# Pooling mixer of a decoder trunk: band products from fp32 to two fp32r products, the mixer's scale folded into the maps, norm sums by two additions

**Trace summary.** One profiled execution on the slowest core, in us unless ns is written; L12 is line 12 of the kernel. 1 busy time (PEld: TensorE's weight loads), 2 busy tenths in 40 slices (PEclk: granted clock), 3 DMA queues, 4 the chain that ended last, 5 costly groups with the idle time before them and its releaser, 6 DMA issues.

```text
span 2025.1 us, 30656 instructions
## 1 busy us (share of the span) xinstructions
PE 1998.7 (99%) x12536; PEld 1958.3 (97%) x12536; DVE 925.3 (46%) x1629; ACT 537.1 (27%) x961; POOL 45.6 (2%) x88
## 2 busy tenths in 40 slices
PE   7999999999999999999999999999999999999999
PEld 7997879999999999999999999999999999999998
DVE  5457765483333333343333588633333333333433
ACT  5323342242212121213121333412121221212131
POOL 0210001100000000000000000000000000000000
PEclk9999999999999999999999998999999999999999
DMA  6510102221111011111111110121111110111102
GB/s 212 159 39 22 32 32 83 75 61 42 43 42 62 21 62 36 46 56 43 46 41 42 42 42 5 44 61 43 42 41 41 41 54 29 62 32 50 57 26 86
DMA packets 132321, 106.43 MB, mean 53 GB/s; under 512 B 4755, under 2 KB 126903, under 8 KB 132224
## 3 DMA queue, kind: packets, MB, share of 16 engines
q1 hardware_dynamic: 126784, 90.52, 14.6%
q0 software_dynamic: 5216, 14.78, 2.4%
q10 hardware_dynamic: 248, 0.09, 0.0%
HBM read 94.64 MB, written 10.49 MB: 52 GB/s over the span
## 4 chain that ended last, share of the span: by engine, by line
PE 95%; DVE 3%; ACT 1%; issue 1%; DMA 0%; SPq 0%; DVEq 0%; ACTq 0%
PE out L548 30%; PE out L550 29%; PE out L549 29%; PE out L1015 1%; PE turned L809 1%; PE turned L792 1%; PE scores L758 1%; PE scores L663 0%; PE turned L630 0%; ACT scores_sb L1298 0%; PE turned L610 0%; DVE norm_sum L1497 0%; DVE w_lo L1488 0%; DVE scores_sb L1731 0%; DVE conv_y L1784 0%
## 5 line engine op out<-in xcount | busy, mean ns | idle before, releaser
L548 PE MATMUL out<-act_hi,w_hi 128*128 128x352 f32 (+1 forms) x2160 | 714.2, 331 | 4.9 <-DVE act_lo L1520 4.0
L550 PE MATMUL out<-act_hi,w_lo 128*128 128x352 f32 (+1 forms) x2160 | 703.0, 325 | 0.0
L549 PE MATMUL out<-act_lo,w_hi 128*128 128x352 f32 (+1 forms) x2160 | 701.0, 325 | 0.0
L548 PE MATMUL out<-hid_hi,w_hi 128*128 128x352 f32 (+1 forms) x1536 | 501.3, 326 | 0.0
L550 PE MATMUL out<-hid_hi,w_lo 128*128 128x352 f32 (+1 forms) x1536 | 499.7, 325 | 0.0
L549 PE MATMUL out<-hid_lo,w_hi 128*128 128x352 f32 (+1 forms) x1536 | 497.7, 324 | 0.0
L548 PEld LDWEIGHTS out<-act_hi,w_hi 128*128 128x128 f32 x2160 | 408.3, 189 | 13.3 <-issue 12.0
L549 PEld LDWEIGHTS out<-act_lo,w_hi 128*128 128x128 f32 x2160 | 408.7, 189 | 1.0 <-issue 0.2
L550 PEld LDWEIGHTS out<-act_hi,w_lo 128*128 128x128 f32 x2160 | 408.0, 189 | 0.0
L1841 DVE TENSOR_TENSOR residual<-out,residual 128x352 f32<-128x352 f32 (+1 forms) x408 | 213.1, 526 | 399.1 <-PE out L550 398.8
L1076 ACT ACTIVATE w_hi<-raw 128x1024 fp32r<-128x1024 f32 x156 | 161.1, 1052 | 639.3 <-PE out L550 639.2
(11 more groups left out here) (204 smaller groups left out, 902.2 us busy)
## 6 DMA issues: line engine op xcount, KB each, us to landing
raw<-in_w_up SPq DMA_DIRECT2D x64, 512.0 KB, 4.1
raw<-in_w_down SPq DMA_DIRECT2D x64, 512.0 KB, 3.4
raw<-in_w_in_even SPq DMA_DIRECT2D x18, 512.0 KB, 3.8
x_rows<-in_x_prompt SPq DMA_DIRECT2D x8, 512.0 KB, 6.9
raw<-in_w_out_even SPq DMA_DIRECT2D x8, 512.0 KB, 3.4
out_y_prompt<-y_rows SPq DMA_DIRECT2D x8, 512.0 KB, 2.9
x_spill<-residual POOLq DMA_DIRECT2D x2, 1408.0 KB, 6.4
x_again<-x_spill POOLq DMA_DIRECT2D x16, 176.0 KB, 2.6
```

Source lines behind the costliest of these rows:

```text
L548: nc.tensor.matmul(out, lhs[0], rhs[0], start=first, stop=False)
L549: nc.tensor.matmul(out, lhs[0], rhs[1], start=False, stop=False)
L550: return nc.tensor.matmul(out, lhs[1], rhs[0], start=False, stop=last)
```

**Starting point.**

- time, median of 3 runs: 2029.13 us (2026.97 to 2029.85)
- the profiled execution: 2026.93 us, its span 2025.1 us
- PE busy: 1998.7 us (99%)
- DVE busy: 925.3 us (46%)
- ACT busy: 537.1 us (27%)

**Reference program.**

```python
h = rmsnorm(x, norm_mix[1])
# 4 groups of 256 channels, trailing windows 2, 4, 8, 16
dlt = pooled - h                       # pooled: mean of the last w rows of h in each group
y = jnp.einsum('btgc,gce->btge', dlt, w_pool)   # one 256x256 map for each group
x = x + y * pool_scale                 # a scale for each channel
x = x + sqrelu_mlp(rmsnorm(x, norm_mlp[1]), w_up[1], w_down[1])
```

**Modification.**

- `z` is split as it leaves PSUM: ACT writes `z_hi` with the token's factor as scale (`split_map_hi`), DVE writes `z_lo` as factor times PSUM less `z_hi` (`split_map_lo`) and frees the bank. The state rows are split in the same way (`split_states_lo`). `band` is fp32r and not split. Each band product becomes two fp32r matmuls.
- The mixer's scale goes into the columns of `w_pool` in `raw` (`scale_pool_w`, two DVE instructions of 1024 elements), before anything reads them; `add_windows` becomes one plain addition of 512 elements for each half. One more DMA brings the scale, broadcast to all partitions, right behind that of the bands.
- `norm_reduce` adds chunks 0, 1 to 2, 3 (704 elements), then the two halves (352), in place of one reduction over four strided chunks.
- ACT's copy of the state rows moves ahead by one tile (behind tile 0's split).

```diff
@@ window_tile
-                        own = z[0:n, i % 3, P * c:P * (c + 1)]
-                        terms = [(own, band[0:n, P * gi:P * gi + n_own], 0, n_own, True)]
+                        terms = [((z_hi[0:n, i % 3, ch], z_lo[0:n, i % 3, ch]), band[0:n, P * gi:P * gi + n_own],
+                                  0, n_own, True)]
...
-                            ins_ = nc.tensor.matmul(out[:, at_ + o:at_ + o + width], tokens, b, start=first, stop=last)
+                            to = out[:, at_ + o:at_ + o + width]
+                            nc.tensor.matmul(to, tokens[0], b, start=first, stop=False)
+                            ins_ = nc.tensor.matmul(to, tokens[1], b, start=False, stop=last)
@@ map_pool_state
-                pe.wait_ge(raw_in[i], 16 * ((W_POOL + i) // 2 + 1))
+                pe.wait_ge(pool_w_scaled, i + 1)
@@ scalar
+            def split_map_hi(i):
+                n = TILES[i][1] - TILES[i][0]
+                act.wait_ge(norm_rs_done, (3, 4, 5)[i // 3] + 1)
+                for half_ in range(2):
+                    m = map_output(i, half_)
+                    act.wait_ge(out_ready, m + 1)
+                    if i >= 3:
+                        act.wait_ge(out_ready, window_output(i - 2, half_) + 1)
+                    nc.scalar.activation(z_hi[0:n, i % 3, 512 * half_:512 * (half_ + 1)], out_bank[m % 4][0:n, :],
+                                         ACT.Copy, scale=rs_rows[0:n, i:i + 1]).then_inc(z_split, 1)
             for i in range(9):
-                act.wait_ge(out_ready, map_output(i, 1) + 1)
+                split_map_hi(i)
...
-                if i == 1:
-                    act.wait_ge(out_ready, M_POOL)
+                if i == 0:
                     for half_ in range(2):
                         act.wait_ge(state_mapped, half_ + 1)
@@ norm_reduce
-                nc.vector.tensor_reduce(norm_sum[:, half_, 0:c1 - c0], norm_buf[:, :, 0:c1 - c0].rearrange("p c n -> p n c"),
-                                        AX_X, ALU.add).then_inc(norm_summed, 1)
+                first, second = norm_buf[:, 0:2, 0:c1 - c0], norm_buf[:, 2:4, 0:c1 - c0]
+                nc.vector.tensor_tensor(first, first, second, ALU.add).then_inc(norm_paired, 1)
+                dve.wait_ge(norm_paired, i + 1)
+                nc.vector.tensor_tensor(norm_sum[:, half_, 0:c1 - c0], norm_buf[:, 0, 0:c1 - c0],
+                                        norm_buf[:, 1, 0:c1 - c0], ALU.add).then_inc(norm_summed, 1)
@@ normed_passes
+                        if n == 2 and p == 1 and oc in (1, 2):
+                            scale_pool_w(oc - 1)
@@ vector
+            def split_map_lo(i):
+                n = TILES[i][1] - TILES[i][0]
+                for half_ in range(2):
+                    m = map_output(i, half_)
+                    dve.wait_ge(z_split, 2 * i + half_ + 1)
...
+                    nc.vector.scalar_tensor_tensor(out=z_lo[0:n, i % 3, cols], in0=out_bank[m % 4][0:n, :],
+                                                   scalar=rs_rows[0:n, i:i + 1], in1=f32(z_hi[0:n, i % 3, cols]),
+                                                   op0=ALU.mult, op1=ALU.subtract).then_inc(out_freed, 1)
@@ add_windows
-                    for cc in range(4):
-                        c = 4 * half_ + cc
-                        x = xT[:, c, t0 + skip:t1]
-                        ins_ = nc.vector.scalar_tensor_tensor(out=x, in0=out_bank[m % 4][:, P * cc + skip:P * cc + t1 - t0],
-                                                              scalar=prm[:, R_SCALE + c:R_SCALE + c + 1], in1=x,
-                                                              op0=ALU.mult, op1=ALU.add)
-                    ins_.then_inc(out_freed, 1)
+                    x = xT[:, 4 * half_:4 * (half_ + 1), t0 + skip:t1]
+                    win = out_bank[m % 4][:, :].rearrange("p (c n) -> p c n", c=4)[:, :, skip:t1 - t0]
+                    nc.vector.tensor_tensor(x, win, x, ALU.add).then_inc(out_freed, 1)
@@ vector, the start of the stage
-                          lambda: (scale_map(0), scale_map(1), add_windows(0), scale_map(2)))
+                          lambda: (split_map_lo(0), split_states_lo(), split_map_lo(1), add_windows(0), split_map_lo(2)))
```

More of the change, by code:

```diff
@@ L267, in trunk_kernel @@
         pool_rows, _ = place("pool_rows", [P, D], F32, norm_buf_at)
-        band, a = place("band", [P, B_COLS], F32, a)
+        band, a = place("band", [P, B_COLS], F32R, a)
         rs_rows, a = place("rs_rows", [P, 10], F32, a)
         pool_state, a = place("pool_state", [P, KC, NB_S * PM], F32, a)
+        scale_rows, a = place("scale_rows", [P, D], F32, a)
         assert a <= nc.sbuf_usable_end, (a, nc.sbuf_usable_end)
@@ L274, in trunk_kernel @@
         assert a <= const_at + 4 * C_COLS
-        z, a = place("z", [P, 3, D], F32, shared)
-        z_states, a = place("z_states", [P, D], F32, a)
+        z_hi, a = place("z_hi", [P, 3, D], F32R, shared)
+        z_lo, a = place("z_lo", [P, 3, D], F32R, a)
+        z_states_hi, a = place("z_states_hi", [P, D], F32R, a)
+        z_states_lo, a = place("z_states_lo", [P, D], F32R, a)
         assert a <= h_at
@@ L314, in trunk_kernel @@
         norm_root, norm_rs_done = sem("norm_root"), sem("norm_rs_done")
-        norm_hi = sem("norm_hi")
+        norm_hi, norm_paired = sem("norm_hi"), sem("norm_paired")
         act_ready = sem("act_ready")
@@ L535, in _ @@
                 .then_inc(pool_state_in, 16)
-            pool.dma_start(band[:, :], ins["bands"]).then_inc(bands_in, 16)
+            pool.dma_start(band[:, :], ins["bands"].bitcast(F32R)).then_inc(bands_in, 16)
+            pool.dma_start(scale_rows[:, :], ins["pool_scale"].broadcast_to([P, D])).then_inc(scale_in, 16)
             pool.wait_ge(pool_copied, 2)
@@ L1006, in window_tile @@
                             b = B_PREV + 64 * PREV_ROWS.index(pn) + 16 * gi
-                            terms.append((z[0:pn, (i - 1) % 3, P * c:P * (c + 1)], band[0:pn, b:b + 16], 0, 16, False))
+                            terms.append(((z_hi[0:pn, (i - 1) % 3, ch], z_lo[0:pn, (i - 1) % 3, ch]), band[0:pn, b:b + 16],
+                                          0, 16, False))
                         if i == 8:
                             ns = NB_S * PM
-                            terms.append((own, band[0:n, B_NEW + NS * gi:B_NEW + NS * (gi + 1)], n_own, NS, True))
-                            terms.append((z_states[0:ns, P * c:P * (c + 1)],
+                            terms.append(((z_hi[0:n, i % 3, ch], z_lo[0:n, i % 3, ch]),
+                                          band[0:n, B_NEW + NS * gi:B_NEW + NS * (gi + 1)], n_own, NS, True))
+                            terms.append(((z_states_hi[0:ns, ch], z_states_lo[0:ns, ch]),
                                           band[0:ns, B_STATE + NS * gi:B_STATE + NS * (gi + 1)], n_own, NS, False))
@@ L1070, in split_hi @@
             def split_hi(w, g=0, per_group=0, last=None):
-                act.wait_ge(raw_in[w % 2], g * (8 * per_group) + 16 * (w // 2 + 1))
+                if W_POOL <= w < W_POOL + 2 and per_group == 0:
+                    act.wait_ge(pool_w_scaled, w - W_POOL + 1)
+                else:
+                    act.wait_ge(raw_in[w % 2], g * (8 * per_group) + 16 * (w // 2 + 1))
                 if w >= 4:
@@ L1948, in add_windows, with scale_pool_w @@
                     dve.wait_ge(out_ready, m + 1)
-                    for cc in range(4):
-                        c = 4 * half_ + cc
-                        x = xT[:, c, t0 + skip:t1]
-                        ins_ = nc.vector.scalar_tensor_tensor(out=x, in0=out_bank[m % 4][:, P * cc + skip:P * cc + t1 - t0],
-                                                              scalar=prm[:, R_SCALE + c:R_SCALE + c + 1], in1=x,
-                                                              op0=ALU.mult, op1=ALU.add)
-                    ins_.then_inc(out_freed, 1)
+                    x = xT[:, 4 * half_:4 * (half_ + 1), t0 + skip:t1]
+                    win = out_bank[m % 4][:, :].rearrange("p (c n) -> p c n", c=4)[:, :, skip:t1 - t0]
+                    nc.vector.tensor_tensor(x, win, x, ALU.add).then_inc(out_freed, 1)
+            def scale_pool_w(i):
+                dve.wait_ge(raw_in[i], 16 * ((W_POOL + i) // 2 + 1))
+                if i == 0:
+                    dve.wait_ge(scale_in, 16)
+                by_k = raw[:, i, :].rearrange("p (g k n) -> p g k n", g=2, k=2)
+                scale = scale_rows[:, 512 * i:512 * (i + 1)].rearrange("p (g n) -> p g n", g=2)\
+                    .unsqueeze(2).to_broadcast([P, 2, 2, 256])
+                nc.vector.tensor_tensor(by_k, by_k, scale, ALU.mult).then_inc(pool_w_scaled, 1)
             normed_passes(2, M_POOL - 24, W_POOL,
-                          lambda: (scale_map(0), scale_map(1), add_windows(0), scale_map(2)))
+                          lambda: (split_map_lo(0), split_states_lo(), split_map_lo(1), add_windows(0), split_map_lo(2)))
             for c in range(KC):
```

(2 more changed lines are left out.)

23 lines of the change are left out of this document (15 added, 8 removed).

**After the run.** Change in run time: +0.15%.

The changed kernel takes 2031.09 us (median of 20 runs, 2028.98 to 2034.57), the kernel before 2027.41 us beside it (20 runs, 2024.29 to 2030.70). The ratio is 1.0015, its 95% interval 1.0009 to 1.0021: slower, by less than 0.2%. The profiled execution took 2029.46 us, its span 2027.7; that of before took 2026.93 and 2025.1. The forecast was 2031.6 and "same". So the loss is small, 0.8 us in one comparison of medians and 3.7 in the other.

What follows compares the result with a forecast made beforehand. PE, busy for 99% of the span, was taken to bound the kernel. Waits removed (-1.1, -1.0), waits added (+1.2) and clock (+3.4) gave +2.5 us on 2029.13, so 2031.6; the 8-in-10 range was 2025 to 2041.

Steps and rivals of the forecast that it cites:

- same: Forecast verdict on the whole kernel's time: a difference within 0.2% (4.06 us) of before; chance 0.57.
- The exchange of band products, 0 us: Pooling windows: 304 fp32r matmuls replace 304 fp32 instructions, each still bound by its weight load of about 0.109 us; 0 us.
- Rival B: Pooling windows: narrow fp32r products stream slower and outlast their loads; +12.9 us less 0.9, 2041; chance 0.17.
- rival C: Pooling windows: fp32r weight loads take half of fp32 ones; -16.6 us, 2012 to 2016; chance 0.05.
- The sums, -1.1 and -1.0: Shorter sums and window additions on DVE remove PE's waits at norm 1 (-1.1 us) and ahead of tile 5's windows (-1.0).
- The start of the stage, +0.4 and +0.8: Pooling start: the new splits make PE wait ahead of tile 0's windows (+0.4 us) and of map 2 (+0.8).
- The waits together, -0.9: Whole kernel: waits removed and added, -1.1 - 1.0 + 1.2 = -0.9 us, without any clock effect.
- The clock, +3.4: Pooling stage: fewer streamed columns bring two more slow stretches of 3.4 us, each costing 1.7; +3.4 us.
- the five more that I allowed: Pooling stage: upper end of the forecast's own range, one slow stretch fewer to five more, 2026 to 2037.
- a bound of -1.7: Lower bound of the clock term: one slow stretch fewer, tile 5's, behind PE's idle time; -1.7 us.
- The time, 2031.6: Whole kernel: forecast time, 2029.13 us for the kernel before plus 2.5.
- rival A: Pooling stage: the clock doesn't mind less streaming, only waits count; -0.9 to -2.6 us, 2026.5 to 2028.2; chance 0.19.

Runs made afterwards that it cites:

- e5: The kernel before with only the norm sums made by two additions in place of the strided reduction; 2021.55 us, ratio 0.9974 to the kernel before.
- e4: The changed kernel with the norm sums as one strided reduction again; 2033.92 us, ratio 1.0028 to the kernel before.
- e12: Same code as e10, run again beside the changed kernel on one chip; 2022.89 us, ratio 0.9973 to the kernel before.
- e6: The kernel before with only split z and fp32r bands, without the sums by additions or the folded scale; 2035.22 us, ratio 1.0035 to the kernel before.
- e10: The changed kernel with the state rows' split issued behind tile 1's on ACT and DVE; 2025.11 us, ratio 0.9987 to the kernel before.
- The second set: The unaltered changed kernel timed again in 11 later runs; 2029.92 us, ratio 1.0005 to the kernel before.
- e1: The changed kernel with each own band product streaming its band repeatedly, up to 256 columns; 2020.52 us, ratio 0.9967 to the kernel before.
- e3: e2 with every own band product filled to 128 columns and the sample products to 64; 2014.46 us, ratio 0.9943 to the kernel before.
- e8: Same code as e3, run again; 2017.83 us, ratio 0.9946 to the kernel before.
- e2: The changed kernel with z and bands back in fp32, sums by additions and folded scale kept; 2018.61 us, ratio 0.9954 to the kernel before.
- e7: Same kernel as e2, run again; 2019.67 us, ratio 0.9973 to the kernel before.

**Why the prediction was right.**

**The exchange of band products, 0 us: right.** 190 to 192 ns for a load and 0.109 to 0.112 us for a product, 0.109 before. Rival B, slower narrow products, and rival C, shorter loads, are both refuted by these rows. The rule quoted with C (the Trainium skill, "TensorE: Matmul & The Clock Gate", "Weight-path perf modes", a faster load for other types than FP32) doesn't hold for fp32r here: 192 ns stand against fp32's 191.

**The sums, -1.1 and -1.0: right.** e5 shows both in full, e4 the first one coming back. The pairs last 0.89 and 0.53 us, by the changed kernel's groups of DVE:

```profile
L1523 DVE TENSOR_TENSOR norm_buf<-norm_buf 128x704 f32<-128x704 f32 x14 | 12.4, 887 | 2.4 <-ACT norm_buf L1107 2.4
...
L1525 DVE TENSOR_TENSOR norm_sum<-norm_buf 128x352 f32<-128x352 f32 x14 | 7.4, 525 | 0.5
```

**The start of the stage, +0.4 and +0.8: right in place, cause and nearly in size.** The idle times are 0.22 and 0.45, but they count from the end of a matmul, whose duration holds its latency; what a wait costs is read from start to start. PE's timeline, two lines of before, then the first map matmul of the changed kernel:

```profile
1194.66 0.28 PE L548 MATMUL out<-w_hi,act_hi 128*128 128x256 f32 x1
1201.99 0.36 PE L548 MATMUL out<-w_hi,act_hi 128*112 128x256 f32 x1
```

```profile
1189.57 0.28 PE L554 MATMUL out<-w_hi,act_hi 128*128 128x256 f32 x1
```

From the first map matmul to the first window it is 1195.58 - 1189.57 = 6.01 us, before 1200.29 - 1194.66 = 5.63: 0.38 more. From there to map 2 it is 1198.00 - 1195.58 = 2.42, before 1.70: 0.72 more (0.61 of it gone in e12, whose stretch is 1.81). Both hang on ACT and DVE in the order that I gave. ACT's and DVE's timelines of the changed kernel:

```profile
1192.71 1.37 ACT L1107 ACTIVATE norm_buf<-residual 128x1408 f32<-128x1408 f32 x1
1193.98 1.24 ACT L1457 ACTIVATE z_hi<-out,rs_rows 128x512 fp32r<-128x512 f32 x2
1195.12 1.07 ACT L1467 ACTIVATE z_states_hi<-scores 120x512 fp32r<-120x512 f32 x2
1196.08 1.27 ACT L1457 ACTIVATE z_hi<-out,rs_rows 128x512 fp32r<-128x512 f32 x2
```

```profile
1194.68 1.41 DVE L1972 SCALAR_TENSOR_TENSOR z_lo<-out,rs_rows,z_hi 128x512 fp32r<-128x512 f32 x2 [2.54 <-ACT z_hi L1457]
1196.01 1.28 DVE L1980 TENSOR_TENSOR z_states_lo<-scores,z_states_hi 120x512 fp32r<-120x512 f32 x2
1197.21 1.40 DVE L1972 SCALAR_TENSOR_TENSOR z_lo<-out,rs_rows,z_hi 128x512 fp32r<-128x512 f32 x2
```

`z_hi` starts as the square ends (1193.98 and 1194.08), and 0.7 us later DVE follows; map 2 starts 0.8 us after 1197.21, where DVE takes up tile 1's `z_lo`. In these rows each instruction starts about 0.1 us before the one ahead of it has ended, and I had added them end to end, which is part of the 0.1 us that is missing.

**The waits together, -0.9: measured -1.7** in clock-free time, and -1.3 from start to start. The two waits that went had been priced by their idle times, 1.1 and 1.0; from start to start they cost more, 1.44 - 0.16 = 1.28 at norm 1 (424.34 to 425.78) and 4.04 - 2.90 = 1.14 at tile 5 (its map, 1230.15 to 1234.19, against a map without a wait). With +0.38 and +0.72 that makes -1.3. The rest lies within what the measure is off by.

**The clock, +3.4: the net was near, the term was mis-sized in its parts.** The loss rose by 4.1 us, so the sum came out (+2.4 of clock-free time and loss together, against +2.5). But it is the net of larger numbers of opposite sign. The kernel with the bands alone loses 4.6 us more than before (e6 against its kernel before, 19.9 and 15.3, with 1.5 us of standard error), and the changed kernel 7.7 more than the one with the sums alone (19.8 against e5's 12.1; the folded scale differs too); that is nearly three to four and a half stretches at 1.7 us, where I had counted two. The profile has 30.6 us at 1.2 GHz in the stage where there were 13.6: in stretches of 3.4 us, nine for four, the last of the five more that I allowed. And the sums give back 3.2 us of clock loss (e5: 15.3 to 12.1), or 1.6 with fp32r bands in place (e4's 21.4 to 19.8), which stood in the prediction only as a bound of -1.7, one stretch fewer. The parts don't add up to the whole, as e10 and e12 show too, where 0.45 us of waiting is tied to 5 us of clock. The prediction took the clock to follow the columns alone and booked the wait at the start of the stage at its own length; that the clock answers to the order there as well was not in it, and that the parts came near +3.4 net was luck.

**The time, 2031.6 against 2031.09: luck in part.** The forecast stood on a kernel before of 2029.13 us, the median of 3 runs; with 20 runs it is 2027.41. The medians lie 3.7 us apart, not 2.5, and the two errors cancel. The second set has them 0.8 apart. "Same" was right both times.

That little streaming lowers the clock here is shown by e1, where the waits stay and only columns come in (9.5 us of loss gone), and by e3 and e8 against e2 and e7; rival A, that the clock doesn't mind, falls. e2 and e7 (7 to 11 us of loss gone) agree, but they take the waits at the start away along with the fp32r products. How much of the bands' share is their fewer columns and how much the later start that the split brings isn't shown: e10 and e12 take back 5 us without a column more. Whether the number of columns or the pauses of the array between them count, the runs don't tell; no kernel separated them.

**What to carry to other kernels.**

Where matmuls are bound by their weight loads, a change that halves the streamed columns has no price in its own row, and may have one in the granted clock behind it: look at the clock ahead of and behind the stretch, and fill the products with columns that cost next to nothing under the load. In a kernel that PE bounds, look at the short waits in such a stage too: removing one can gain more than its length, as it did here; take a change apart before it is kept or dropped, since here one part (the sums, -0.26%) was worth keeping and the other (the bands, +0.35%) was not. With stretches that come and go between executions, compare spans times granted clock over many runs, not two profiles.

**What the runs showed of the hardware.**

- The granted clock fell to 0.50 while PE was busy for 3.40 of 3.40 us and its weight loads as well (1228.70 to 1232.10, then 1232.10). The Trainium skill, "TensorE: Matmul & The Clock Gate", Part 1, ties the clock to how busy the engine has lately been; a busy share as the profile counts it doesn't foretell these falls, and e1's profile has two, 13.6 us, in place of four, 30.6 us, with added columns as the only difference.
- A moving operand that repeats a band up to 256 columns costs next to nothing under a load: e1's window stages at full clock take 3.56 to 3.58 us (1204.50 to 1208.06, 1231.02 to 1234.60) against 3.49, its clock-free time is 2009.5 against 2009.2.
- An fp32r product of 16, 112 or 128 columns costs its load, 0.109 to 0.112 us, as half of an fp32 one does (0.109).
- The strided reduction of 4 x 352 elements takes 2.67 us, and additions of 704 and 352 elements take 0.89 + 0.53 = 1.42 us.
